# Second attention with its projections split by head slots and issued between attention units

## The edit

The panels of the second attention come in another order: the first key panel, the query panels of slots 0 to 3, the first value panel, the memory queries, and only then those of slots 4 to 7. The norm sets of eight heads become sets of four, so there are ten sets instead of six. The units come as slots 0 to 3, memory, slots 4 to 7. Six panels are projected before the first unit; the other five are issued as halves (one token tile each) in steps 0 to 6 of the units' pipeline, with the norms of the later heads on VectorE, their square roots and copies on ScalarE, and their transposes on TensorE, among the same steps. The transposed heads that come late go to PSUM bank 7, and the banks of the transposed probabilities and of the products with the values change with the step. VectorE's split of the first output panel moves from steps 5 and 6 to steps 8 and 9. Nothing of the arithmetic is left out.

```diff
-B_ORDER = (("kv", 0), ("kv", 1), *(("b_in", n) for n in range(7)), ("kv", 2), ("kv", 3))
+B_ORDER = (("kv", 0), ("b_in", 0), ("b_in", 2), ("b_in", 4), ("kv", 2), ("b_in", 6),
+           ("kv", 1), ("b_in", 1), ("b_in", 3), ("b_in", 5), ("kv", 3))
...
+            halves = []
+            for half in range(2):
+                c = half * PC
+                halves.append([(proj[:, :, c:c + PC], 4, ROWS["kv_k"].start, 0, None, 6 * half + 1)] + [
+                    (proj[:, :, B_Q0 + g * 512 + c:B_Q0 + g * 512 + c + PC], 4, ROWS["b_q"].start + g * HEAD, 1 + g, None, 6 * half + 2 + g)
+                    for g in range(3)])
+            return [(mk, 4, rk, None, None, 0)] + halves[0] + [(mq, 4, rq, None, None, 6)] + halves[1]
...
-            return [("two", s, 0) for s in range(SLOTS // 2)] + [("mem", 0, tt) for tt in range(TT)] + [("one", s, 1) for s in range(SLOTS)]
+            first, rest = ([("two", s, 0) for s in range(2 * h, 2 * h + 2)] + [("one", s, 1) for s in range(4 * h, 4 * h + 4)] for h in range(2))
+            return first + [("mem", 0, tt) for tt in range(TT)] + rest
...
-        TURN_BANK = (2 * (scored(LATE_TURN + 2) % 2), 4 + sum(PANELS_ATTN) % 2)
+        TURN_BANK = (2 * (scored(LATE_TURN + 2) % 2), 7)
+        B_UNIT = len(units(0))
+        TAIL_PT, TAIL_PV, TAIL_UNIT = 6, 7, 8
...
+        def pT_bank(e):
+
+            return bank[4 + e % 2] if e < B_PT else bank[7 if e - B_PT < TAIL_PT else 4 + 3 * ((e - B_PT) % 2)]
+
+        def pv_bank(u):
+
+            return bank[6 + u % 2] if u < B_UNIT else bank[6 if u - B_UNIT < TAIL_PV else 6 - (u - B_UNIT) % 2]
...
+            def project_half(j, tt):
+
+                n = PANELS_ATTN[0] + j
+                if tt == 0:
+                    panels.take()
+                    pe.wait_ge(S["attn_read"], n - 1)
+                project_tile(n, tt, xT if B_ORDER[j][0] == "kv" else xT2)
...
+                    elif l and u - n0 in (0, 6, TAIL_UNIT):
+                        pe.wait_ge(S["turnq_act"], TURNS[0] + {0: 5, 6: 6, TAIL_UNIT: TURNS[1]}[u - n0])
...
+                def turn_late(ready, group, evicted):
+
+                    if evicted:
+                        pe.wait_ge(S["pT"], B_PT + evicted)
+                    turn_heads(1, ready, (group,), TURN_BANK[1])
+
+                def ahead_of_values(n):
+
+                    if n == 0:
+                        project_half(6, 0)
+                    elif n == 1:
+                        project_half(6, 1)
+                        turn_late(6, 8, 0)
+                        project_half(7, 0)
+                    elif n == 2:
+                        project_half(7, 1)
+                    elif n in (3, 4):
+                        project_half(8, n - 3)
+                    elif n in (5, 6):
+                        project_half(10, n - 5)
+
+                def behind_values(n):
+
+                    if n == 4:
+                        turn_late(7, 7, 3)
+                        project_half(9, 0)
+                        project_half(9, 1)
+                    elif n == 5:
+                        turn_late(8, 1, 4)
+                    elif n == 6:
+                        turn_late(9, 3, 5)
+                    elif n == 7:
+                        turn_late(10, 5, 6)
...
-                    elif l and n == 1:
-                        last_panel = sum(PANELS_ATTN) - 1
-                        project_tile(last_panel, 1)
-                        pe.wait_ge(S["attn_read"], last_panel)
-                        turn_heads(1, 6, (8,), TURN_BANK[1])
...
+                    if l:
+                        ahead_of_values(n)
                     if n >= 3:
                         with_values(n0 + n - 3)
+                        behind_values(n)
...
-                    project_tokens(2, n_proj, turn=n_turn)
+                    project_tokens(1, n_proj, turn=n_turn)
                     wait_xT(n_turn + 1)
-                    project_tokens(2, n_proj + 2, xT2)
-                    turn_heads(1, 2, (9, 6, 7))
-                    project_tokens(2, n_proj + 4, xT2)
-                    turn_heads(1, 3, (0, 1))
-                    project_tokens(2, n_proj + 6, xT2)
-                    turn_heads(1, 4, (2, 3))
-                    project_tokens(1, n_proj + 8, xT2)
-                    project_tokens(1, n_proj + 9)
-                    turn_heads(1, 5, (4, 5))
-                    panels.take()
-                    pe.wait_ge(S["attn_read"], n_proj + 9)
-                    project_tile(n_proj + 10, 0)
+                    project_tokens(2, n_proj + 1, xT2)
+                    turn_heads(1, 2, (9, 6))
+                    project_tokens(1, n_proj + 3, xT2)
+                    turn_heads(1, 3, (0,))
+                    project_tokens(1, n_proj + 4)
+                    turn_heads(1, 4, (2,))
+                    project_half(5, 0)
+                    turn_heads(1, 5, (4,))
+                    project_half(5, 1)
...
-                    def beside():
-                        panel(10)
-                        turned_heads((8,), TURN_BANK[1])
+                    def beside(n):
+                        if n == 1:
+                            panel(6)
+                            turned_heads((8,), TURN_BANK[1])
+                        elif n == 2:
+                            panel(7)
+                        elif n == 3:
+                            head_std(1, 6)
+                            head_std(1, 7)
+                        elif n == 4:
+                            panel(8)
+                            turned_heads((7,), TURN_BANK[1])
+                            panel(9)
+                        elif n == 5:
+                            head_std(1, 8)
+                            head_std(1, 9)
+                            turned_heads((1,), TURN_BANK[1])
+                        elif n == 6:
+                            panel(10)
+                            turned_heads((3,), TURN_BANK[1])
+                        elif n == 7:
+                            turned_heads((5,), TURN_BANK[1])
...
+                    if l and n == 0:
+                        norm_turn(1, 5)
+                    elif l and n in (2, 3):
+                        norm_squares(1, n + 4)
+                    elif l and n == 5:
+                        norm_squares(1, 8)
+                        norm_squares(1, 9)
                     if 1 <= n <= n_units:
                         sums(n0 + n - 1)
                     if l == 0 and n == 1:
...
                         norm_turn(0, 4)
                     elif l == 0 and n == 3:
                         compress_weights()
-                    if n == (n_units + 1, 5)[l]:
+                    if n == (n_units + 1, 8)[l]:
                         out_high(l, 0)
-                    if n == (n_units + 2, 6)[l]:
+                    if n == (n_units + 2, 9)[l]:
                         out_low(l, 0)
                     if n >= 4:
                         finish(n0 + n - 4)
+                    if l and 3 <= n < 7:
+                        norm_turn(1, n + 3)
...
-                    for i in range(N_SETS[1]):
+                    for i in range(5):
                         norm_heads(1, i)
```

More of the change, by code:

```diff
@@ L599, in head_sets @@
                         (mq, 4, rq, None, None, 13)]
-            sets = [(proj[:, :, B_Q0 + g * 512:B_Q0 + (g + 1) * 512], SLOTS, ROWS["b_q"].start + g * HEAD, 1 + g, None, 4 + 2 * g) for g in range(3)]
-            return [(mk, 4, rk, None, None, 0), (proj[:, :, 0:512], SLOTS, ROWS["kv_k"].start, 0, None, 2)] + sets + \
-                [(mq, 4, rq, None, None, 9)]
+            halves = []
[5 more added lines that the diff above has]
+            return [(mk, 4, rk, None, None, 0)] + halves[0] + [(mq, 4, rq, None, None, 6)] + halves[1]
         PANELS_ATTN = (13, 11)
-        N_SETS = (5, 6)
+        N_SETS = (5, 10)
         N_READY = (6, 6)
@@ L670, in halves @@
             return range(before, before + -(-n_blocks(u) // 4))
+        B_PT = halves(B_UNIT)[0]
+        def pT_bank(e):
+            return bank[4 + e % 2] if e < B_PT else bank[7 if e - B_PT < TAIL_PT else 4 + 3 * ((e - B_PT) % 2)]
+        def pv_bank(u):
+            return bank[6 + u % 2] if u < B_UNIT else bank[6 if u - B_UNIT < TAIL_PV else 6 - (u - B_UNIT) % 2]
         def unit_stat(u, name):
@@ L888, in turn_o @@
                     else:
-                        pe.wait_ge(S["pv_read"], (n_out - 4, n_out, n0 + SLOTS // 2 + TT, n0 + SLOTS // 2 + TT)[b])
+                        pe.wait_ge(S["pv_read"], (n0 + 6, n_out, n0 + 8, n0 + 8)[b])
                     for kk_ in range(2):
@@ L1570, in scores @@
                         pe.wait_ge(S["score_exp"], q - 1)
-                    if u <= n0 + 1:
-                        pe.wait_ge(S["turnq_act"], sum(TURNS[:l + 1]) - 1)
+                    if l == 0 and u <= n0 + 1:
+                        pe.wait_ge(S["turnq_act"], TURNS[0] - 1)
+                    elif l and u - n0 in (0, 6, TAIL_UNIT):
```

(69 more changed lines are left out.)

## The program it belongs to

```python
h = rmsnorm(x, attn_norm[layer])
mem_kv = rmsnorm(mem, mem_norm[layer]) @ w_mem_kv[layer]
k_s, v_s = jnp.split(rmsnorm(x, kv_norm) @ w_kv_shared, 2, axis=-1)   # 8 slots of 64
k_shared = rope(rmsnorm(split_heads(k_s, DIL_SLOTS), kv_k_norm), pos)
v_shared = split_heads(v_s, DIL_SLOTS)
q, q_mem = jnp.split(h @ b_w_in[i], [B_Q], axis=-1)    # 3 groups x 8 slots x 64, and 4 memory heads
o_main = dilated_attention(q, k_shared, v_shared, b_q_norm[i])   # q normed and turned; three windows per slot
o_mem = memory_attention(q_mem, mem_kv, mem_q_norm[layer], mem_k_norm[layer])
x = x + jnp.concatenate([o_main, o_mem], axis=-1) @ b_w_out[i]
x = x + squared_relu_mlp(rmsnorm(x, mlp_norm[layer]), w_up[layer], w_down[layer])
```

## The kernel as it stood

| | before |
|---|---|
| median of 3 runs | 2208.82 us (2195.22 to 2212.46) |
| profiled execution | 2197.04 us, its span 2195.2 us |
| TensorE matmul busy | 2170.5 us (99%) |
| VectorE busy | 1781.5 us (81%) |
| ScalarE busy | 1072.0 us (49%) |
| mean granted TensorE clock | 0.997 |

### Profiler output for the unedited kernel

One profiled execution on the slowest core, in us unless ns is written; L12 is line 12 of the kernel. 1 busy time (PEld: TensorE's weight loads), 2 busy tenths in 40 slices (PEclk: granted clock), 3 DMA queues, 4 the chain that ended last, 5 costly groups with the idle time before them and its releaser, 6 DMA issues.

```text
span 2195.2 us, 40251 instructions
## 1 busy us (share of the span) xinstructions
PE 2170.5 (99%) x15594; PEld 1898.8 (86%) x15594; DVE 1781.5 (81%) x2161; ACT 1072.0 (49%) x1568; POOL 35.1 (2%) x44
## 2 busy tenths in 40 slices
PE   9999999999999999999999999999999999999999
PEld 8999899989999888888888888888888998877998
DVE  6886887778877789898988989898788777568777
ACT  6545400045366578787777878775473000342000
POOL 0000000000000000000000000000000000000000
PEclk9999999999999999999999999999999999999999
DMA  7333477643335799999999999995503555323554
GB/s 255 117 117 118 153 249 233 221 150 135 119 120 180 289 399 387 355 403 344 386 379 369 390 352 397 356 414 211 206 21 126 184 189 191 135 77 116 192 190 155
DMA packets 74117, 514.64 MB, mean 234 GB/s; under 512 B 8224, under 2 KB 8352, under 8 KB 14736
## 3 DMA queue, kind: packets, MB, share of 16 engines
q1 hardware_dynamic: 69552, 493.37, 59.8%
q0 software_dynamic: 4448, 19.59, 2.3%
HBM read 499.29 MB, written 13.63 MB: 234 GB/s over the span
## 4 chain that ended last, share of the span: by engine, by line
PE 87%; DVE 8%; DMA 2%; ACT 1%; issue 1%; SPq 0%; DVEq 0%; ACTq 0%
PE wide L372 30%; PE wide L1292 24%; PE wide L1291 24%; DMA ring<-in_weights 1%; DVE ring_lo L2472 1%; PE wide L1379 1%; PE wide L1638 1%; PE wide L1081 1%; PE wide L1089 1%; DMA ring_more<-in_weights 1%; PE wide L1624 1%; PE wide L869 0%; DVE ring_lo L3012 0%; PE wide L1504 0%; PE wide L1597 0%
## 5 line engine op out<-in xcount | busy, mean ns | idle before, releaser
L372 PE MATMUL wide<-ring_hi,hT_hi 128*128 128x512 f32 x664 | 262.3, 395 | 0.4 <-DVE ring_lo L3118 0.4
L1292 PE MATMUL wide<-ring_hi,hT_lo 128*128 128x512 f32 x664 | 262.1, 395 | 0.0
L2061 ACT ACTIVATE gate_s<-wide 128x512 f32<-128x512 f32 x43 | 25.8, 599 | 469.5 <-PE wide L1292 469.5
L3012 DVE TENSOR_TENSOR ring_more_lo<-ring_more,ring_hi 128x1024 fp32r<-128x1024 f32 x192 | 225.6, 1219 | 33.0 <-ACT ring_hi L2101 29.1
L372 PE MATMUL wide<-xT_hi,ring_hi 128*128 128x256 f32 x864 | 243.1, 281 | 1.1 <-DVE xT_lo L2460 1.0
L1292 PE MATMUL wide<-xT_hi,ring_lo 128*128 128x256 f32 x864 | 242.8, 281 | 0.0
L1291 PE MATMUL wide<-xT_lo,ring_hi 128*128 128x256 f32 x864 | 242.5, 281 | 0.0
L3012 DVE TENSOR_TENSOR ring_lo<-ring,ring_hi 128x1024 fp32r<-128x1024 f32 x192 | 226.3, 1220 | 18.6 <-ACT ring_hi L2101 16.0
L372 PE MATMUL wide<-mix_xT_hi,mix_hi 128*128 128x256 f32 x816 | 237.7, 291 | 0.8 <-DVE ring_lo L2472 0.7
L1292 PE MATMUL wide<-mix_xT_hi,ring_lo 128*128 128x256 f32 x832 | 233.4, 281 | 0.0
L1291 PE MATMUL wide<-xT_lo,mix_hi 128*128 128x256 f32 x816 | 229.3, 281 | 0.0
(11 more groups left out here) (557 smaller groups left out, 4794.0 us busy)
## 6 DMA issues: line engine op xcount, KB each, us to landing
ring<-in_weights SPq DMA_DIRECT2D x315, 1024.0 KB, 4.8
ring_more<-in_weights SPq DMA_DIRECT2D x120, 1024.0 KB, 6.3
xT<-in_weights SPq DMA_DIRECT2D x24, 1024.0 KB
routed_x<-xe_tm POOLq DMA_DIRECT2D x13, 512.0 KB, 7.0
ln_row<-in_ln_rows POOLq DMA_DIRECT2D x4, 1024.0 KB, 5.1
xe_tm<-routed_x SPq DMA_DIRECT2D x8, 512.0 KB
routed_x<-y_tm SPq DMA_DIRECT2D x7, 512.0 KB, 8.6
x_tm<-in_x SPq DMA_DIRECT2D x2, 512.0 KB, 4.8
```

The costliest lines, as they stand in the source:

```text
L372: ins = self.pe.matmul(out, lhsT, rhs, start=start, stop=stop)
L1292: return pe.matmul(out, lhsT[1], rhs[0], start=False, stop=stop)
L2061: act.activation(gate_s[:, slot, :, :], b[:].rearrange("p (m t) -> p m t", m=2), func).then_inc(sems["out"], 1)
L3012: tt_(lo[:, c], w[:, c], panel_hi(k)[:, c].bitcast(F32), ALU.subtract).then_inc(S["panel_split"], 1)
```

## Forecast, written ahead of the run

The prediction took TensorE to bound the kernel; 2.1 us of gaps hidden less 2 to 3 us of new waits gave no change, within 0.2%: 2206 us, range 2194 to 2215 us.

## On the chip

The kernel now needs 0.8% more time.

The changed kernel takes 2217.77 us (median of 12 runs, 2216.38 to 2219.47). The kernel before, run beside it and counted with its first three, takes 2196.56 us (12 runs, 2193.42 to 2212.46). The ratio, close to that of the means, is 1.008, with a 95% interval of 1.0059 to 1.010: slower, by about 1%. The two medians divided give 1.0097.

The account below looks back on a forecast made before the run.

Parts of the forecast that it names:

- the new waits: Short tight places at late transposed heads, next slots' scores and work meeting behind them: estimated to give back 2 to 3 us.
- the lower clock: From first scores to output projection, 1945 to 1990 us: the prediction counted gaps and waits, with no clock term.
- the four late norm sets: VectorE among the early units: four sets, about 4 us each; about 36 + 18 us in some 80 us, which fits.
- The late heads' chain: Last transposed heads need VectorE's norm finished just before; next scores follow through a ScalarE copy; within 2 to 3 us.
- the gaps they stood in: TensorE before 1970 us: five panels, about 35 us of work, moved among early units hide 2.1 us of gaps.
- four table loads more: ScalarE: square roots between exponentials reload its table about four times, at 1.28 us each; it has room.
- The prediction's rival: In-order queues block each other, some 3 us in each of eight steps: 24 us, about 2232 us; over 1% slower 0.03.
- The sum of the prediction: Whole kernel: 2.1 us gained less 2 to 3 us given back, no change within 0.2%, named as 2206 us.

## Looking back

### Why the prediction was wrong

The prediction was no change: 2206 us, in a range of 2194 to 2215 us. Measured were 2217.77 us against 2196.56 us for the kernel before, a ratio of 1.008 (1.0059 to 1.010). Two steps of it failed: the new waits were priced at 2 to 3 us, and the lower clock that followed them was put at nothing.

**The main cause.** For the first seven units of the second attention the change sends every product with the values to one PSUM bank, where the kernel before used two in turn. Each product then waits until VectorE has scaled the one just before it, and VectorE does that scaling near the end of a step, behind a maximum that needs TensorE's own scores of the same step. In the changed kernel's trace four such waits take 6.65 us, and two more, for late transposed heads, take 2.65 us. In the fourth of these six waits the granted TensorE clock falls to 0.50 (1.2 GHz), where it stays for most of the rest, and TensorE is busy 15.8 us longer. Given two banks again, with everything else of the change kept, the kernel took 2202.84 us: 14.9 of the 21.2 us came back, for 6.65 us of waits. The single bank alone, put into the kernel before, gave 2227.58 us. This is the waits and the clock in the changed kernel, by stretches (start:end, length, then busy time of TensorE matmul, its weight load, VectorE, ScalarE and GpSimd, then the granted clock, DMA share and GB/s):

```profile
1945.00:1967.00 22.00, 17.95 (x98) 14.06 (x96) 15.21 (x32) 10.83 (x26) 0.00 (x0) 1.00 0.21 83
1967.00:2012.20 45.20, 37.68 (x161) 30.76 (x160) 20.84 (x54) 15.32 (x37) 0.00 (x0) 0.58 0.00 1
```

The clock is 1.00 while the first waits (1.62, 1.47 and 0.96 us) go by, and 0.58 on average in the 45 us that follow. With 85 extra matmuls in the six waits, banks and order unchanged, the mean clock stayed at 0.997 or 0.998 in ten of ten runs, and the kernel took 2212.43 us, 5.3 us less, with 20 us of useless matmuls added. The Trainium skill ("TensorE: Matmul & The Clock Gate", section "What's actually happening") says that "the default state is throttled, and activity releases the throttle". Those ten runs agree. The rows of the changed kernel agree only in part: its clock was at 0.50 from 1982 to 2009 us with TensorE busy 26.22 of 27 us, and at 1.00 from 1978.5 to 1981.5 us with TensorE busy 0.30 of 3 us.

Why one bank forces a strict turn is stated by the Trainium skill ("PSUM — Partial Sum Buffer", section "PSUM bank collisions raise a hardware error"): two engines may not use the same 32 partitions of one bank at once, even at different bytes. The products here fill all 128 partitions. No run here shows what would happen; each kernel here waits by semaphore.

**The price of the new waits was far too low.** The prediction gave them 2 to 3 us. Measured were 9.30 us in the six waits, against 2.0 us of waits in the corresponding part before (0.92, 0.48 and 0.61 us). The prediction took the four late norm sets to fit, since VectorE had enough free time on average. It did: VectorE was busy 36.05 of the 67.2 us from 1945 us to the output projection. But the scaling stood behind 2.8 us of squares in one step and behind a 2.29 us split in another, and with one bank TensorE had no step of slack. Even without any late norm, with the single bank alone in the kernel before, VectorE was idle for 6.73 us until the scores of a step came, and TensorE then waited 2.07 us for its scaling. The bank functions were in the diff, and their waits (one unit back, not two) were not priced. The late heads' chain was named as a tight place and was one, with 1.47 and 1.18 us. There ScalarE's copy stood behind a table load of 1.28 us and four exponentials.

**The clock was left out.** The sum counted idle time only, at full speed. Idle time explains 6.3 us of the 22.1 us that the trace shows (11.6 us after, 5.3 us before); the other 15.8 us are longer busy time, nearly all of it the lower clock. This is the step that decided the outcome.

**What was right.** The projections did fill the gaps they stood in: from 1868 to 1945 us TensorE was busy 76.90 us of 77, with the scores of five units among them. ScalarE has four table loads more, as predicted, and had room for them on average. The prediction's rival, engines blocking each other in their queues at some 3 us in each of eight steps, 24 us in all, came near in size (21.2 us measured), and the blocking was there. But the waits were fewer and shorter, 0.96 to 2.91 us in six places, and the clock did the rest, so its size was met in part by luck.

**The starting point was off.** The sum of the prediction (2.1 us gained, 2 to 3 us lost) from 2208.82 us gives about 2209 us; the 2206 us it names don't follow from it. Its VectorE work is off by a little too: four sets at about 4 us are 16 us, not 18, which decides nothing. And it took 2208.82 us for the kernel before, a median of three. That kernel has two groups of times by itself, 14 of 25 runs at 2193.8 to 2199.3 us with a clock of 0.997 or more, and 11 at 2208.2 to 2213.7 us with 0.988 to 0.991. The first median fell into the upper one. Where the clock falls in those runs wasn't seen, since the one trace of the kernel before is of the lower group.

**What stays open.** With two banks the kernel was still at 2202.84 us. Its trace has waits of 3.43 and 1.57 us for late heads, and a mean clock of 0.62 from 1960 to 1970 us. Putting ScalarE's copies of these heads ahead of its exponentials brought 2200.98 us: the wait became one of 2.61 us for another ScalarE copy, behind a table load of 1.28 us and four exponentials. That these waits are the remaining 4 to 6 us over the lower group of the kernel before is argued from the traces. No kernel without them was run.

### What to carry to other kernels

When work is interleaved into a pipeline and takes the PSUM banks that used to alternate, price the missing bank first: count how many steps back its wait reaches, and what stands ahead of the releasing instruction in the other engine's queue, above all whether something there waits for the very engine that is waiting. An engine's average free time says nothing on that. And where TensorE bounds a kernel, a handful of waits of one to three microseconds close together may cost about twice their own length again through the granted clock (here 15.8 us for 6.3 us of added idle time, and 19.9 us for 10.3 us with the single bank alone); look at the clock by stretch, not at its mean over the span (0.989 here for a loss of 1%), and if a short wait can't be removed, see whether work can be put into it.

### What the runs showed of the hardware

No single long pause was needed for the clock to fall. In the changed kernel waits of 1.62, 1.47 and 0.96 us, with matmuls between them, preceded the drop, which came within the next, of 1.18 us. A busy TensorE did not bring the clock back at once, and a pause did not always find it low:

```profile
1945.00:1968.00 23.00, 18.77 (x103) 14.63 (x101) 15.21 (x32) 11.83 (x30) 0.00 (x0) 1.00 0.20 79
1968.50:1978.00 9.50, 7.85 (x44) 6.81 (x44) 4.16 (x12) 3.24 (x8) 0.00 (x0) 0.50 0.00 0
1978.50:1981.50 3.00, 0.30 (x3) 0.30 (x3) 2.61 (x4) 1.71 (x5) 0.00 (x0) 1.00 0.00 0
1982.00:2009.00 27.00, 26.22 (x93) 21.32 (x93) 10.78 (x30) 6.52 (x15) 0.00 (x0) 0.50 0.00 1
```

From 1985 to 2000 us TensorE was busy without a break at 0.50, on products of 64 rows or 64 columns for the most part. The clock was back at 1.00 from 2009.5 to 2012 us, among transposes and a wait, at 0.50 from 2012.5 to 2015 us, and at 1.00 from 2016 us on, in the dense output projection.

The fall is not certain in each run. With 39 matmuls in the waits, the same program took 2206.0 to 2207.6 us in four runs (clock 0.997 or 0.998) and 2213.8 to 2216.9 us in six (0.992 or 0.993). What decides it isn't shown. And one 128x128 fp32 matmul took 0.236 us of TensorE and left two entries in the trace (170 for 85 matmuls), while eight transposes of the same size left eight entries and took 1.09 us.
